# The layer norm behind the experts computed by diagonal products on TensorE

## The edit

The last pass (times the reciprocal root, plus the shift) no longer stands ahead of the transposes. TensorE lays the shift, transposed, into the target banks by products of the row `b` with one column of the identity, and adds to it the product of the centered tile with a diagonal matrix that holds the reciprocal roots, so that one product transposes and scales. ScalarE makes the diagonal matrix, in the memory of `SELW`. The fillers between the experts and the norm, and those after tile 0's transposes, go. The normed `X` itself is made by VectorE after the low parts. Tile 1's diagonal products stand after the first half of tile 0's high products; ScalarE takes tile 0's root first, and the high weight tiles are put in between its other work.

```diff
@@ -144,6 +144,7 @@
         ST = sb("ST", [P, 512])
         FLAG = sb("FLAG", [1, DEPTH], I32)
         SEL, SELW = sb("SEL", [P, T, 2 * SLOTS]), sb("SELW", [P, T, 2 * SLOTS])
+        NORM_DIAG = SELW
         bank = [ctx.enter_context(nc.psum_tensor(f"bank{i}", [P, 512], F32)) for i in range(8)]
 
         def cut(off, *shape):
@@ -314,6 +315,7 @@
         m_hi, o_hi, o_lo_first, o_lo = (sem(n) for n in (
             "mixed_high_ready", "out_high_ready", "out_low_first_ready", "out_low_ready"))
         diag_ready, rows_done, gelu_done = (sem(n) for n in ("inverse_diagonal_ready", "inverse_rows_done", "gelu_done"))
+        x_prepared, diag_made = sem("x_prepared"), sem("norm_diagonal_made")
         out_ready, stored, square_sum = sem("out_ready"), sem("stored"), sem("square_sum")
 
 
@@ -730,7 +732,6 @@
             last.then_inc(ao_ready, 1)
             rows_of_x(0)
             next_norm_rows(0, 1)
-            pool.wait_ge(x_ready, 3)
             low_tiles(S_QKV, range(3 * TILES))
             pool.wait_ge(x_ready, 4)
             norm_rows(2)
@@ -745,7 +746,6 @@
                 nc.gpsimd.tensor_tensor(OUT_LOW[0][c], out_row(0, c), OUT_HIGH[0][c], ALU.subtract).then_inc(o_lo_first, 1)
             rows_of_x(1)
             next_norm_rows(1, 3)
-            pool.wait_ge(x_ready, 7)
             low_tiles(S_IN2, range(3 * TILES))
             pool.wait_ge(x_ready, 8)
             norm_rows(4)
@@ -803,7 +803,7 @@
                 pe.wait_ge(tr_act, k // 2)
                 pe.wait_ge(tr_dve, k // 2)
 
-            def normed_and_first_chunk(name, source, ready, n0, s, after):
+            def normed_and_first_chunk(name, l, s):
 
                 g, width = s["g0"], s["widths"][0]
                 HH, HL, LH = (XHI, 0), (XHI, 1), (XLO, 0)
@@ -816,39 +816,72 @@
                             last = nc.tensor.matmul(bank[g % 2 * 2 + t][:, 0:width], x[:, c, t * P:(t + 1) * P],
                                                     s["bufs"][q][half][:, c % 2, 0:width],
                                                     start=(kind is HH and c == 0),
-                                                    stop=(c == C - 1 and kind is kinds[-1] and kind is not HH and
-                                                          (t == 1 or kind is HL)))
+                                                    stop=(c == C - 1 and kind is (LH if t else HL)))
                     return last
 
                 def x_high(t, half):
                     pe.wait_ge((tr_act, tr_dve)[half], TR[name][0] // 2 + t + 1)
 
-                transposes_by_token(name, source, ready, n0, [0])
-                keep_clock(7, after)
+                def norm_blocks(t):
+
+                    for h in range(2):
+                        k = TR[name][0] + 2 * t + h
+                        pe.wait_ge(tr_dve if k % 2 else tr_act, (k - 4) // 2 + 1)
+                        for j in range(4):
+                            c = 4 * h + j
+                            yield h, j, bank[4 + k % 4][:, j * P:(j + 1) * P], slice(c * P, (c + 1) * P)
+
+                def shift_by_token(t):
+
+                    pe.wait_ge(ln_loaded, 16 * (2 * l + 2))
+                    for h, j, block, features in norm_blocks(t):
+                        nc.tensor.matmul(block, LNR[:, 1, features], ident[:, 0:1].broadcast_to([P, P]),
+                                         start=(j == 0), stop=False, skip_group_check=True)
+
+                def scaled_transposes(t):
+
+                    pe.wait_ge(diag_made, 2 * l + t + 1)
+                    pe.wait_ge(x_prepared, 4 * l + 2 * t + 2)
+                    for h, j, block, features in norm_blocks(t):
+                        last = nc.tensor.matmul(block, X[:, t, features], NORM_DIAG[:, t, :], start=False, stop=(j == 3),
+                                                skip_group_check=True)
+                        if j == 3:
+                            last.then_inc(tr_done, 1)
+
+                shift_by_token(0)
+                scaled_transposes(0)
+                shift_by_token(1)
                 pe.wait_ge(pj_free[0], g - 1)
                 for q in range(TILES):
                     if q % 2 == 0:
                         x_high(0, q // 2)
                     pe.wait_ge(w_hi, s["k0"] + q + 1)
                     products(0, q, [HH])
+                    if q == TILES // 2 - 1:
+                        scaled_transposes(1)
                 for q in range(TILES // 2):
                     pe.wait_ge(w_lo, s["k0"] + q + 1)
                     products(0, q, [HL])
-                transposes_by_token(name, source, ready, n0, [1])
                 pe.wait_ge(x_lo, s["x0"] + 2)
                 for q in range(TILES):
                     products(0, q, [LH])
                 for half in range(2):
                     x_high(1, half)
-                pe.wait_ge(x_lo, s["x0"] + 4)
                 pe.wait_ge(pj_free[1], g - 1)
-                for q in range(TILES):
+                for q in range(TILES // 2):
+                    products(1, q, [HH, HL])
+                pe.wait_ge(x_lo, s["x0"] + 3)
+                for q in range(TILES // 2):
+                    products(1, q, [LH]).then_inc(w_used, 1)
+                for q in range(TILES // 2, TILES):
                     pe.wait_ge(w_lo, s["k0"] + q + 1)
-                    if q >= TILES // 2:
-                        last = products(0, q, [HL])
-                        if q == TILES - 1:
-                            last.then_inc(pj_done, 1)
-                    products(1, q, [HH, HL, LH]).then_inc(*((w_used, 1) if q < TILES - 1 else (pj_done, 1)))
+                    last = products(0, q, [HL])
+                    if q == TILES - 1:
+                        last.then_inc(pj_done, 1)
+                    products(1, q, [HH, HL])
+                    pe.wait_ge(x_lo, s["x0"] + 4)
+                    products(1, q, [LH]).then_inc(*((w_used, 1) if q < TILES - 1 else (pj_done, 1)))
+
             def project(g, i, lhsT, rhs, kt, tiles=range(T)):
 
                 pe.wait_ge(*arrived(i))
@@ -1240,7 +1273,6 @@
                         first_rows=first_halves,
                         columns_ready=(early_loaded[0], 16 * (6 * AHEAD // POOL + 2) * (l + 1)))
                 scatter_by_half(n)
-                keep_clock(7, 5)
                 with pe.If(more > 0):
                     s = over[l]
                     pe.drain().then_inc(over_free[l], 1)
@@ -1351,7 +1383,7 @@
             moe_layer(0, "ln0")
 
 
-            normed_and_first_chunk("ln1", X, x_ready, 2, S_QKV, 2)
+            normed_and_first_chunk("ln1", 0, S_QKV)
             for n in range(1, 5):
                 split_project_t(S_QKV, n)
             split_project(S_QKV, 5)
@@ -1368,7 +1400,7 @@
             moe_layer(1, "ln2")
 
 
-            normed_and_first_chunk("n1", X, x_ready, 6, S_IN2, 2)
+            normed_and_first_chunk("n1", 1, S_IN2)
             pe.wait_ge(diag_ready, 1)
             for t in range(T):
                 last = nc.tensor.matmul(bank[7][:, t * P:(t + 1) * P], ones, INVERSE_DIAG[:, t, :], start=True, stop=True)
@@ -1508,9 +1540,15 @@
                     src = bank[4 + k % 4][:, :].rearrange("p (c s) -> p c s", s=P)
                     nc.scalar.copy(XT[:, 4 * h:4 * h + 4, t * P:(t + 1) * P], src).then_inc(copied, 1)
 
-            def high_input(name, t, gain=None):
-
-                for h, copied in enumerate((tr_act, tr_dve)):
+            def make_diagonal(l, t):
+
+                act.wait_ge(x_prepared, 4 * l + 2 * t + 1)
+                nc.scalar.activation(NORM_DIAG[:, t, :], ident, ACT.Copy, scale=rs_l[:, t:t + 1]).then_inc(diag_made, 1)
+
+            def high_input(name, t, gain=None, halves=range(2)):
+
+                for h in halves:
+                    copied = (tr_act, tr_dve)[h]
                     k = TR[name][0] + 2 * t + h
                     act.wait_ge(tr_done, k + 1)
                     src = bank[4 + k % 4][:, :].rearrange("p (c s) -> p c s", s=P)
@@ -1732,11 +1770,20 @@
             evac_token("ln0", 1)
             moe_layer(0)
 
-            for t in range(T):
-                norm_root(t)
-                if t == 0:
-                    high_tiles(S_QKV, range(TILES))
-                high_input("ln1", t)
+            def norm_by_features(l, name, s, gain=None):
+
+                norm_root(0)
+                make_diagonal(l, 0)
+                high_tiles(s, [0])
+                high_input(name, 0, gain, [0])
+                high_tiles(s, [1])
+                norm_root(1)
+                high_input(name, 0, gain, [1])
+                make_diagonal(l, 1)
+                high_tiles(s, [2, 3])
+                high_input(name, 1, gain)
+
+            norm_by_features(0, "ln1", S_QKV)
             for n in range(6):
                 dest = (OQ if n < 3 else OK)[:, 4 * ((n - 1) % 2):4 * ((n - 1) % 2) + 2, :] if 0 < n < 5 else \
                     OV[:, 0, 512 * (n // 5):512 * (n // 5) + 512]
@@ -1755,12 +1802,7 @@
```

(43 more changed lines are left out.)

## The program it belongs to

```python
def layer_norm(x, g, b):
    xf = x.astype(jnp.float32)
    mu = jnp.mean(xf, axis=-1, keepdims=True)
    var = jnp.mean(jnp.square(xf - mu), axis=-1, keepdims=True)
    y = (xf - mu) * lax.rsqrt(var + LN_EPS) * g.astype(jnp.float32) + b.astype(jnp.float32)
    return y.astype(x.dtype)
...
        f = hier_moe(x, w_router_group[i], b_router_group[i], w_router_expert[i], b_router_expert[i],
                     w_gate[i], w_up[i], w_down[i])
        x = layer_norm(DN_ALPHA * x + f, ln2_g[i], ln2_b[i])
```

## Where the time went without the edit

| what | value |
|---|---|
| median of 3 runs (range) | 1518.52 us (1516.85 to 1519.75) |
| the profiled execution's own time | 1515.62 us |
| its span | 1513.3 us |
| TensorE matmul busy (PE) | 1463.3 us, 97% of the span |
| weight load (PEld) | 884.6 us |
| VectorE (DVE) | 566.1 us |
| ScalarE (ACT) | 475.7 us |
| GpSimd (POOL) | 154.9 us |
| granted clock, mean | 0.997 |

### Its profile

The page is one execution under the profiler, slowest core; times in us unless marked ns, Lnnn a source line. Parts: engine busy times, 40 slices in busy tenths (PEclk is TensorE's granted clock), DMA queues, the critical chain, the costliest instruction groups (busy, mean ns, idle before and its releaser), DMA issues.

```text
span 1513.3 us, 19291 instructions
## 1 busy us (share of the span) xinstructions
PE 1463.3 (97%) x7758; PEld 884.6 (58%) x7758; DVE 566.1 (37%) x1169; ACT 475.7 (31%) x837; POOL 154.9 (10%) x126
## 2 busy tenths in 40 slices
PE   8989999999999999999999999999989999999998
PEld 6756454544544444977544545445434686888886
DVE  5675111111111113037321111211111489699975
ACT  4551111111111113456111111111111562577654
POOL 0211000000000002952100000000000620001200
PEclk9999999999999999999999999999999999999999
DMA  8655999999999999735899999999999855554410
GB/s 301 246 227 223 405 422 427 428 428 426 428 428 427 426 424 400 289 147 237 329 411 425 429 427 428 427 427 427 428 427 409 320 200 202 188 211 180 168 55 28
DMA packets 76229, 502.70 MB, mean 332 GB/s; under 512 B 4720, under 2 KB 6000, under 8 KB 49136
## 3 DMA queue, kind: packets, MB, share of 16 engines
q1 hardware_dynamic: 75280, 495.18, 80.3%
q0 software_dynamic: 864, 6.29, 1.0%
HBM read 500.40 MB, written 1.05 MB: 331 GB/s over the span
## 4 chain that ended last, share of the span: by engine, by line
PE 83%; DVE 7%; DMA 5%; ACT 2%; issue 2%; SPq 1%; POOL 0%; DVEq 0%; ACTq 0%
PE bank L1110 26%; PE bank L1143 14%; PE bank L969 9%; PE bank L1056 7%; DMA ring<-in_w_up 4%; PE bank L1426 3%; PE bank L1070 3%; PE bank L1454 3%; DVE w_low L2494 2%; PE bank L878 2%; PE bank L1428 2%; PE bank L1003 2%; PE bank L897 1%; PE bank L816 1%; DVE arena L2518 1%
## 5 line engine op out<-in xcount | busy, mean ns | idle before, releaser
L1110 PE MATMUL bank<-ring,arena 128*64 128x512 f32 x1280 | 283.6, 598 | 12.9 <-issue 10.1
L1110 PEld LDWEIGHTS bank<-ring,arena 128*64 128x64 f32 x1280 | 94.2, 138 | 197.3 <-issue 195.8
L1110 PE MATMUL bank<-arena 128*64 128x512 f32 x576 | 168.3, 592 | 2.4 <-issue 2.4
L2113 DVE TENSOR_TENSOR arena<-arena,bank 128x512 f32<-128x512 f32 x32 | 22.0, 687 | 382.3 <-PE bank L1110 382.3
L1143 PE MATMUL bank<-ring,arena 128*64 128x512 f32 x640 | 141.7, 595 | 2.4 <-ACT arena L1608 2.4
L1426 PE MATMUL bank<-x_split,w_high 128*128 128x512 f32 (+1 forms) x408 | 136.3, 385 | 0.2 <-DVE x_split L1921 0.2
L1056 PEld LDWEIGHTS bank<-SEL,x_by_row 128*128 128x128 f32 x1024 | 116.7, 192 | 25.8 <-issue 24.3
L2127 DVE SCALAR_TENSOR_TENSOR y_low<-bank,ST,y_high 128x512 fp32r<-128x512 f32 x64 | 48.0, 751 | 202.4 <-ACT y_high L1612 202.4
L1056 PE MATMUL bank<-SEL,x_by_row 128*128 128x128 f32 x1024 | 122.8, 278 | 0.0
L1612 ACT ACTIVATE y_high<-bank,ST 128x512 fp32r<-128x512 f32 x64 | 44.0, 687 | 245.6 <-PE bank L1143 245.6
L1110 PEld LDWEIGHTS bank<-arena 128*64 128x64 f32 x576 | 55.4, 137 | 109.7 <-issue 109.7
(11 more groups left out here) (370 smaller groups left out, 2285.2 us busy)
## 6 DMA issues: line engine op xcount, KB each, us to landing
ring<-in_w_gate SPq DMA_DIRECT2D x32, 2048.0 KB, 27.6
ring<-in_w_up SPq DMA_DIRECT2D x32, 2048.0 KB, 22.9
ring<-in_w_down SPq DMA_DIRECT2D x32, 2048.0 KB, 24.7
arena<-in_w_gate SPq DMA_DIRECT2D x18, 2048.0 KB, 24.5
arena<-in_w_up SPq DMA_DIRECT2D x18, 2048.0 KB, 24.4
arena<-in_w_down SPq DMA_DIRECT2D x18, 2048.0 KB, 26.4
ring<-in_ffn_up SPq DMA_DIRECT2D x12, 2048.0 KB, 7.9
ring<-in_w_in SPq DMA_DIRECT2D x8, 2048.0 KB, 14.0
```

Source lines behind the costliest of these rows:

```text
L1110: last = nc.tensor.matmul(bank[4 + m][64 * e:64 * e + 64, :], XG[:, c, 64 * e:64 * e + 64], w[e][:, c, :], start=(c == 0), stop=(c == C - 1))
```

## Expected

It took TensorE's stream at the two norm waits as the bound: the first place gains 1.3 us or nothing, the second's 1 us is lost and up to 0.8 us more; nearly cancelling, 1518.0 us, range 1515.0 to 1521.3.

## Measured

Slower: a run takes 0.59% more time than it did.

The changed kernel took 1525.93 us (median of 6 runs, 1523.26 to 1530.14) against 1517.42 us for the kernel before (6 runs, 1513.76 to 1519.75). The ratio is 1.0059, with a 95% interval of 1.0038 to 1.0079: slower by 8.5 us between the medians, beyond the range that was predicted.

A forecast was written before the change was run, and what follows sets the result against it.

The forecast's parts named there:

- the one on the gap: First place: 1.56 us idle before tile 0's transposes; diagonal products start near 591.2, or 592.5 to 593 if the gap stays.
- 16 fp32 records at 1.9 us: Both places: eight shifts or eight diagonal products, two fp32 products each, take about 1.9 us against 1.06 us for the transposes.
- that new stream: First place: TensorE's work from tile 0's diagonal products to the next chunk becomes about 16.6 us.
- 14.5 us and twice 0.85: First place: 14.5 us of TensorE's own stream before the change, plus 0.85 us each for tile 0's and tile 1's diagonal products.
- The loss of the gain at the second place: Second place: chunk's end about 1 us earlier, but later weight tile and little GpSimd slack lose it, up to 0.8 us more.
- the near balance that was forecast: Whole kernel: gains and losses at the two places nearly cancel; within 0.2% given chance 0.74.
- The case that the prediction gave for a slower kernel: Gap delays both shifts by 2 us and second place's ScalarE queue loses 1 us: about 1522 us; slower given 0.11.
- ScalarE's queue: Second place, in the slower case: ScalarE's queue loses another 1 us.

## Looking back

### Why the prediction was wrong

The prediction was 1518.0 us, no change; the kernel took 1525.93 us. The change acts at two places, behind the expert sums of each layer (the last products that add the experts' outputs); what counts there is the time from the end of the sums to the projection's second chunk. The main cause of the loss is a stall of TensorE's instruction stream behind the branch over the spare rounds. It ends 5.5 to 5.9 us after the sums, and the change uncovered it and left work behind it that it had meant to do in that time. With the branch and its block taken off TensorE, the changed kernel took 1516.6 us, a ratio of 1.0002 to the kernel before: the whole loss is gone, though every added product and the new order are still there.

The step that failed is the one on the gap. It read the 1.56 us of idle time ahead of the old transposes as a cost of that length that would move forward with the fillers out, so that tile 0's diagonal products would start 2.5 us after the sums, or about 4 us if the gap stayed. But the 1.56 us were only the end of the stall; the 4.45 us of fillers hid the rest. The row held the number: the transposes started 5.85 us after the sums, with their tile ready 3.72 us after them. With the fillers out the stall ended 5.61 us after the sums all the same, and the diagonal products started at 7.26 us, since nearly half of the shift (7 of 16 records) lay behind it too.

As the traces show it, the stall is a wait for instructions. In the four traces with the branch an instruction transfer of 16 KB starts 2.9 to 3.5 us after the sums and takes 1.1 to 1.2 us, at both places; where the stall shows, TensorE goes on 1.3 to 1.6 us after the transfer has ended. In the two traces without the branch none starts within 6.2 us of the sums, and the stall is gone. The Trainium skill, "Runtime: NRT & Kernel Launch", section "Instruction fetch mechanics", says that a taken branch whose target lies outside the two pages of instructions at hand forces a fetch by DMA before execution goes on. The traces agree on the fetch, with 0.74 to 5.64 us of idle time; but TensorE still ran 0, 5, 9 or 24 records behind the branch before it stood, where no wait was open. With the five fillers put into the changed kernel, ten records a place, that count went from 9 to 0 at the first place and from 24 to 5 at the second (two places, so 20 records earlier). That fits a border between fetched pages that keeps its place in the stream; no run moved the border on purpose, so that part is argued. Why the transfer starts only some 3 us after the sums is open, and whether the full weight traffic (DMA share 1.05) slows it was not tried.

A second step was left out: the clock. The prediction took 16 fp32 records at 1.9 us throughout. After 4.54 us of idle time the granted clock stood at 0.50 (1.2 GHz) for 5.27 us, and the first 16 took 3.62 us. This fits the Trainium skill, "TensorE: Matmul & The Clock Gate", Part 1, where the clock follows how busy the array has been. It was sized by putting the five fillers back: the clock stayed at 1.00 and the way from the diagonal products to the second chunk fell from 18.11 to 16.31 us. The total did not fall (1527.13 us), because the fillers held up the shift: the second place's diagonal products began 6.92 us after the sums instead of 2.35. Taking only the fillers from the kernel before cost time, 1521.32 against 1518.06 us. So they were no mere waste there. At the first place they kept the clock: without them it stood at 0.75 and then 0.62 over some 11 us, and no stall was seen. At the second a stall of 5.64 us stood open without them where none was seen with them; whether they covered it or only shifted the code is not shown.

At the first place the 4.98 us add up. The diagonal products start at 7.26 us where the transposes started at 5.85: 1.41. From there to the second chunk the new order takes 16.39 us at full clock (18.74 - 2.35, without the branch) where the old took 14.54: 1.85. The lowered clock adds 18.11 - 16.39 = 1.72. At the second place the stretch grew by 1.90 us: 2.07 us of idle time in the middle of the diagonal products, and a clock of 0.64 over the next 3.94 us, less what the new order saves (0.47 us without the branch) and a wait of 0.64 us for GpSimd that the delay covers.

What held: 16.6 us was forecast for that new stream, and 16.39 measured where nothing stalls it; the terms that were listed for it (14.5 us and twice 0.85) add up to 16.2. The loss of the gain at the second place held too: without the branch its stretch is 20.30 us against 20.77, not a full 1 us shorter, the next chunk waits 0.64 us for GpSimd's low part, and some 41 us further on the change loses 0.9 to 1.1 us to a wait for a later weight tile. That is about what it saves at the two places without the stall (0.42 and 0.45 us), so the near balance that was forecast is there once the stall is away. The case that the prediction gave for a slower kernel named the right thing, the gap delaying the shifts, but priced it at 2 us, with no clock; with 1 us for ScalarE's queue that made 1522 us. Of the 8.5 us, 6.9 are found at the two places and some 0.9 at that later wait; the rest is not shown to belong to the change.

### What to carry to other kernels

Before taking fillers out, ask what else passes in the time they fill: read the idle time behind a branch from the branch, or the last work ahead of it, and not from the end of the filler. If "issue" stands as the releaser in the middle of a run of instructions that wait for nothing, the instructions themselves may be late, and no reordering of data helps; the DMA view then shows a transfer on the instruction queue in that time. Work put into a waiting time behind a taken branch may not run there; move it ahead of the branch, or the branch away, and look at the granted clock in windows of a few us, as the page's row hides such dips.

### What was not expected of the hardware

The stall's end was steady: 5.54 to 5.87 us after the sums in six sightings, in four kernels, while what TensorE did in that time went from nothing to 4.45 us of fillers. Little of it is the transfer itself, 1.11 to 1.21 us: the transfer starts about 3 us after the sums, and TensorE needs 1.30 to 1.62 us more once it has ended.

Whether the stall shows depended on the kernel and the place. At the second place before, the transposes started 4.14 us after the sums, and at the first place without fillers 3.76 us after, with no stall in either. The same transfer is in both traces and ended 4.63 and 4.29 us after the sums; presumably TensorE had instructions enough at hand until then. A stall of 5.64 us stood at the second place once five matmuls were taken out ahead of the branch.
